# The opening's second shift and scale columns summed together, with new orders on VectorE and GpSimd

## The diff under test

The second half's shift and scale columns (`PAIRED`) are no longer four pieces of 512 rows by 512 columns each of one kind, but four pieces of 256 rows with 512 columns of both kinds, side by side in the slot. Each piece is loaded by two transfers, so its semaphore counts 32. VectorE multiplies and adds 1024 columns in one instruction, over both accumulators, two instructions for a piece; TensorE's reductions of both wait for the last of the four pieces. VectorE makes each half's part of hT before it writes the low part of that half's s piece (`between`), and only the low part of hT comes after it. At the turn to layer 1 the low part of s piece 1 is written ahead of block 1's hT and that of q piece 0 behind it; for the turn inside layer 0 nothing changes. GpSimd clears `qz` for layer 1 after the dense step's last `sil` instead of its fourth. The filler products go from 8 to 5 and from 15 to 5.

```diff
@@ -370,6 +370,12 @@
             at0 = (layer * 6 + kind) * KC + k
             return vec[:, 1, at0:at0 + n]
 
+        PAIRED = ada_order[2:4]
+
+        def pair_part(key):
+
+            return 2 * PAIRED.index(key[:4]) + key[4]
+
         def raw3(slot, w=HALF):
             return raw[:, slot, :].rearrange("p (k n) -> p k n", n=HALF)[:, :, 0:w]
 
@@ -380,10 +386,15 @@
             w = P * dense_tiles(key[2]) if key[0] == "ffn" else HALF
             return t[:, slot, :].rearrange("p (k n) -> p k n", n=HALF)[:, :, 0:w]
 
+        def landings(n):
+
+            twice = [m for key, m in raw_at.items() if key[:4] in PAIRED and m <= n and m % RAW == n % RAW]
+            return 16 * (n // RAW + 1 + len(twice))
+
         def arrived(eng, key):
 
             n = raw_at[key]
-            eng.wait_ge(landed[n % RAW], 16 * (n // RAW + 1))
+            eng.wait_ge(landed[n % RAW], landings(n))
             return n % RAW
 
         def write_hi(act, key):
@@ -522,6 +533,12 @@
                 if n >= RAW:
                     sp.wait_ge(raw_used, n - RAW + 1)
                 dst = raw3(n % RAW) if key[0] == "ada" else shaped(raw, n % RAW, key)
+                if key[:4] in PAIRED:
+                    a = 2 * P * pair_part(key)
+                    both = w_ada[0, a:a + 2 * P, PAIRED[0][2] * D:(PAIRED[0][2] + 2) * D].rearrange("(k p) (c n) -> p k c n", p=P, c=2)
+                    for c in range(2):
+                        sp.dma_start(dst[:, c:4:2, :], both[:, :, c, HALF:D]).then_inc(landed[n % RAW], 16)
+                    return
                 sp.dma_start(dst, source(key).rearrange("(k p) n -> p k n", p=P)).then_inc(landed[n % RAW], 16)
 
             sp.dma_start(vec_raw[0:KC, 0, :], rows0["c"][0]).then_inc(c_landed, 16)
@@ -974,7 +991,7 @@
                 turn_inverses(L * NR + POST_MIX)
                 if L == 0:
                     pool.wait_ge(pv_ps, 2)
-                    pool.wait_ge(sil_ready, SD - 2)
+                    pool.wait_ge(sil_ready, SD)
                     query_rows()
                     turn_inverses(POST_FFN)
 
@@ -1004,6 +1021,25 @@
             dve.wait_ge(vecT, 1)
             V.tensor_copy(vec[:, 0, 0:KC], bank(0)[:, 0:KC]).then_inc(vec_ready, 1)
 
+            def pair_sum(key):
+
+                acc = ada_acc[:, :, :].rearrange("p c n -> p (c n)")
+                j = pair_part(key)
+                if j == 0:
+                    dve.wait_ge(ada_out, 2)
+                w = raw3(arrived(dve, key))
+                for k in range(2):
+                    both = w[:, 2 * k:2 * k + 2, :].rearrange("p c n -> p (c n)")
+                    kc = 2 * j + k
+                    if kc == 0:
+                        link(V.tensor_scalar(acc, both, c_act[:, 0:1], None, ALU.mult))
+                    else:
+                        ins = V.scalar_tensor_tensor(acc, both, c_act[:, kc:kc + 1], acc, ALU.mult, ALU.add)
+                        if k == 0:
+                            link(ins)
+                ins.then_inc(raw_used, 1)
+                dve.wait_ge(raw_used, raw_at[key] + 1)
+
             def ada_sum(key):
 
                 n = ada_order.index(key[:4])
@@ -1012,6 +1048,9 @@
                     dve.wait_ge(c_ready, 1)
                 if n >= 2 and h == 0:
                     dve.wait_ge(ada_out, n - 1)
+                if key[:4] in PAIRED:
+                    pair_sum(key)
+                    return
                 acc = ada_acc[:, n % 2, :]
                 w = raw3(arrived(dve, key))
                 for k in range(KC // 2):
@@ -1083,7 +1122,7 @@
                 dve.wait_ge(rstd_ready, place_of(request, i))
                 V.tensor_scalar(xn[:, i, :], x_sb[:, i, :], rstd[:, request, i:i + 1], None, ALU.mult).then_inc(xn_ready, 1)
 
-            def input_parts(n, scale_bias, ps_ready, banks=(0, 1, 2, 3), split=True, parts=range(4)):
+            def input_parts(n, scale_bias, ps_ready, banks=(0, 1, 2, 3), split=True, parts=range(4), between=None):
 
                 for b in parts:
                     if b in ACT_BANKS:
@@ -1093,6 +1132,8 @@
                             l = V.tensor_scalar(hT[:, kc, :], bank(banks[b + 1])[:, (kc % 2) * T:(kc % 2 + 1) * T], scale, bias, ALU.mult,
                                                 *(() if bias is None else (ALU.add,)))
                         l.then_inc(hTf_dve, 1)
+                        if between is not None:
+                            between()
                     if not split:
                         continue
                     dve.wait_ge(hT_hi_ready, 4 * n + b + 1)
@@ -1154,7 +1195,7 @@
                         if between is not None and j == 0:
                             between()
 
-            def turn_over(n, request, which, ys, entry, scale_bias, ps_ready, first, chunks_done, keys):
+            def turn_over(n, request, which, ys, entry, scale_bias, ps_ready, first, chunks_done, ahead, behind_it):
 
                 dve.wait_ge(ada_done, finished[0])
                 weighted(request, which, 0, ys, tmp)
@@ -1165,9 +1206,9 @@
                 renewed(request, 1, tmp, n)
                 dve.wait_ge(ada_done, chunks_done)
                 block_parts(entry, 0, scale_bias, ps_ready, first, between=lambda: normed(request, 1))
-                advance(*keys[0])
-                advance(*keys[1])
+                advance(*ahead)
                 block_parts(entry, 1, scale_bias, ps_ready, first)
+                advance(*behind_it)
 
             for L in range(DEPTH):
                 if L == 0:
@@ -1177,10 +1218,11 @@
                     V.tensor_copy(vec[:, 1, 0:NB], bank(1)[:, P:P + NB]).then_inc(vec_ready, 1)
                     advance(*ada(0, "scale_mix")[0], 1)
                     for half in range(2):
-                        advance("in", 0, "s", half)
+                        advance(*ada(0, "scale_mix")[half], 1)
                         finish(2 * (half + 1))
                         dve.wait_ge(ada_done, 2 * (half + 1))
-                        input_parts(0, modulation(0, 0), (xT_ready, 0), parts=range(2 * half, 2 * half + 2))
+                        input_parts(0, modulation(0, 0), (xT_ready, 0), parts=range(2 * half, 2 * half + 2),
+                                    between=lambda: advance("in", 0, "s", half))
                 chunks = mixer_ada[L]
                 numbers = [ada_order.index(k) for k in chunks]
                 advance("in", L, "q", 1)
@@ -1254,7 +1296,7 @@
                 if L == 0:
                     advance("ffn", "gate", 0, 0)
                     turn_over(0, POST_MIX, 0, [bank(b, 2) for b in Y_MIX], 2, modulation(0, 1), 4, MIX_T[0], FFN_DONE,
-                              (("ffn", "gate", 0, 1), ("ffn", "up", 0, 0)))
+                              ("ffn", "up", 0, 0), ("ffn", "up", 0, 0))
                     order = ffn_order(SD, lambda s: dense_tiles(s) // 2)
                     for j, (kind, s, h) in enumerate(order):
                         if (kind, s, h) == ("up", 1, 0):
@@ -1272,7 +1314,7 @@
                     finish(DENSE_DONE)
                     advance("in", 1, "s", 0)
                     turn_over(1, POST_FFN, 1, [bank(4 + 2 * i, 2) for i in range(NT)], 3, modulation(1, 0), 8, 0, DENSE_DONE,
-                              (("in", 1, "s", 1), ("in", 1, "q", 0)))
+                              ("in", 1, "s", 1), ("in", 1, "q", 0))
 
             def token_lo(i):
 
@@ -1416,7 +1458,7 @@
                     with dve.If(size == 0):
                         n1 = N1 + (e + 1) * PIECES
                         for i in range(RAW):
-                            dve.wait_ge(landed[(n1 + i) % RAW], 16 * ((n1 + i) // RAW))
+                            dve.wait_ge(landed[(n1 + i) % RAW], landings(n1 + i - RAW))
                         dve.wait_ge(ye_hi_ready, result_part(E + e, 1))
                         dve.wait_ge(scat_ps, NT * (E + e + 1))
                         V.nop().then_inc(raw_used, PIECES)
@@ -1460,7 +1502,8 @@
 
                 n = nada[0]
                 nada[0] += 1
-                pe.wait_ge(raw_used, raw_at[ada_order[n] + (1,)] + 1)
+                last = PAIRED[1] if ada_order[n] in PAIRED else ada_order[n]
+                pe.wait_ge(raw_used, raw_at[last + (1,)] + 1)
                 if n >= 2:
                     pe.wait_ge(ada_done, n - 1)
                 acc = ada_acc[:, n % 2, :]
@@ -1596,7 +1639,7 @@
                     pe.wait_ge(vec_ready, 2)
                     first_transposed()
                     ada_reduce()
-                    keep_busy(("in", 0, "s", 0), 6, 8)
+                    keep_busy(("in", 0, "s", 0), 6, 5)
                 else:
                     pe.wait_ge(ada_done, nada[0])
 
@@ -1632,7 +1675,7 @@
                     heads("q", Q_FIRST, 0)
                     for _ in range(2):
                         ada_reduce()
-                    keep_busy(("in", 0, "s", 1), 7, 15)
+                    keep_busy(("in", 0, "s", 1), 7, 5)
                     project("s", S_FIRST, 1, entry)
```

## The program it belongs to

```python
c_act = jax.nn.silu(c)
for l in range(DEPTH):
    mod = jnp.einsum('bd,dm->bm', c_act, w_ada[l]) + b_ada[l]      # 1024 x 6144 weights
    sh_m, sc_m, gt_m, sh_f, sc_f, gt_f = [m[:, None, :] for m in jnp.split(mod, N_MOD, axis=-1)]
    h = rmsnorm(x, g_pre_mix[l]) * (1.0 + sc_m) + sh_m
    y = token_mixer(h, w_in[l], ...)        # q, k, v, u, s projections, attention, spatial gating, w_out
    x = x + (1.0 + gt_m) * rmsnorm(y, g_post_mix[l])
    h = rmsnorm(x, g_pre_ffn[l]) * (1.0 + sc_f) + sh_f
    y = swiglu(h, ...) if l % 2 == 0 else moe_swiglu(h, ...)       # dense, then top 2 of 8 experts
    x = x + (1.0 + gt_f) * rmsnorm(y, g_post_ffn[l])
```

## Where the time went without the edit

| | |
|---|---|
| time, median of 3 | 1472.41 us (1472.32 to 1472.55) |
| the profiled execution | 1472.57 us, span 1470.8 us |
| TensorE busy (products) | 1429.4 us, 97% |
| VectorE busy | 1254.3 us, 85% |
| ScalarE busy | 961.6 us, 65% |
| GpSimd busy | 33.4 us, 2% |
| read from HBM | 471.54 MB, 321 GB/s over the span |
| chain that ended last | PE 85%, DVE 9%, ACT 3%, issue 2%, DMA 1% |
| 28 to 43 us | PE busy 12.15, DVE 14.44 of 15.00 us, clock 1.00, 366 GB/s |
| 43 to 49 us | PE busy 6.00, DVE 4.46 of 6.00 us, clock 0.72, 372 GB/s |
| 49 to 54 us | PE busy 5.00, DVE 2.29 of 5.00 us, clock 1.00, 396 GB/s |

### Profiler output for the unedited kernel

One profiled execution on the slowest core, in us unless ns is written; L12 is line 12 of the kernel. 1 busy time (PEld: TensorE's weight loads), 2 busy tenths in 40 slices (PEclk: granted clock), 3 DMA queues, 4 the chain that ended last, 5 costly groups with the idle time before them and its releaser, 6 DMA issues.

```text
span 1470.8 us, 17256 instructions
## 1 busy us (share of the span) xinstructions
PE 1429.4 (97%) x6960; PEld 1193.8 (81%) x6960; DVE 1254.3 (85%) x982; ACT 961.6 (65%) x813; POOL 33.4 (2%) x51
## 2 busy tenths in 40 slices
PE   5999999999999999999999999999999999999996
PEld 4888788787988888888888888888888888888884
DVE  6788787866788988988898898888889889889886
ACT  3566633335656777777777777767777777777773
POOL 1200000100001000000000000000000000000000
PEclk9999999999999999999999999999999999999998
DMA  9988588775675699999999999999999999999992
GB/s 351 334 287 301 188 282 294 279 256 190 228 261 201 238 365 382 356 371 377 341 355 360 377 367 366 374 333 361 371 378 368 362 364 335 360 375 372 360 376 89
DMA packets 212103, 473.79 MB, mean 322 GB/s; under 512 B 10881, under 2 KB 15145, under 8 KB 212017
## 3 DMA queue, kind: packets, MB, share of 16 engines
q1 hardware_dynamic: 205648, 468.83, 88.6%
q10 hardware_dynamic: 6368, 3.79, 0.9%
HBM read 471.54 MB, written 1.05 MB: 321 GB/s over the span
## 4 chain that ended last, share of the span: by engine, by line
PE 85%; DVE 9%; ACT 3%; issue 2%; DMA 1%; SPq 0%; ACTq 0%; POOL 0%; DVEq 0%; POOLq 0%
PE ps L1498 24%; PE ps L1500 24%; PE ps L1499 24%; DVE ada_acc L1026 4%; DVE w_lo L401 2%; PE ps L1590 2%; PE ps L1519 2%; PE ps L1524 2%; PE ps L1515 2%; DMA raw<-in_w_in_dram 1%; ACT scratch L766 1%; PE ps L1558 1%; ACT scratch L600 1%; PE ps L1841 1%; PE ps L1681 1%
## 5 line engine op out<-in xcount | busy, mean ns | idle before, releaser
L401 DVE TENSOR_TENSOR w_lo<-raw,w_hi 128x2048 fp32r<-128x2048 f32 (+1 forms) x399 | 906.7, 2279 | 120.1 <-ACT w_hi L395 117.1
L395 ACT ACTIVATE w_hi<-raw 128x2048 fp32r<-128x2048 f32 (+1 forms) x399 | 760.5, 1909 | 218.0 <-PE ps L1500 193.9
L1498 PE MATMUL ps<-w_hi,hT_hi 128*128 128x512 f32 (+1 forms) x1096 | 426.3, 389 | 0.5 <-DVE w_lo L401 0.5
L1500 PE MATMUL ps<-w_hi,hT_lo 128*128 128x512 f32 (+1 forms) x1096 | 423.5, 386 | 0.0
L1499 PE MATMUL ps<-w_lo,hT_hi 128*128 128x512 f32 (+1 forms) x1096 | 423.2, 386 | 0.0
L1498 PEld LDWEIGHTS ps<-w_hi,hT_hi 128*128 128x128 f32 x1096 | 205.9, 188 | 43.3 <-DVE w_lo L401 1.5
L1500 PEld LDWEIGHTS ps<-w_hi,hT_lo 128*128 128x128 f32 x1096 | 205.9, 188 | 42.0
L1499 PEld LDWEIGHTS ps<-w_lo,hT_hi 128*128 128x128 f32 x1096 | 206.0, 188 | 40.8
L1498 PE MATMUL ps<-w_hi,actT_hi 128*128 128x512 f32 x536 | 214.2, 400 | 1.7 <-DVE w_lo L401 1.7
L1500 PE MATMUL ps<-w_hi,actT_lo 128*128 128x512 f32 x536 | 209.3, 391 | 0.0
L1499 PE MATMUL ps<-w_lo,actT_hi 128*128 128x512 f32 x536 | 209.1, 390 | 0.0
(11 more groups left out here) (200 smaller groups left out, 1031.1 us busy)
## 6 DMA issues: line engine op xcount, KB each, us to landing
raw<-in_w_gate_up_exp_dram SPq DMA_DIRECT2D x224, 1024.0 KB, 7.4
raw<-in_w_down_exp_dram SPq DMA_DIRECT2D x112, 1024.0 KB, 7.4
raw<-in_w_ada_dram SPq DMA_DIRECT2D x48, 1024.0 KB, 5.4
raw<-in_w_in_dram SPq DMA_DIRECT2D x20, 1024.0 KB, 6.0
raw<-in_w_gate_up_dense_dram SPq DMA_DIRECT2D x20, 1024.0 KB, 6.6
raw<-in_w_down_dense_dram SPq DMA_DIRECT2D x11, 1024.0 KB, 4.9
raw<-in_w_out_dram SPq DMA_DIRECT2D x8, 1024.0 KB, 5.2
raw<-in_w_gate_up_dense_dram SPq DMA_DIRECT2D x4, 512.0 KB, 4.2
```

The lines of the kernel that those rows point to most:

```text
L395: act.activation(shaped(w_hi, m % STAGED, key), shaped(raw, slot, key), ACT.Copy).then_inc(hi_ready, 1)
L401: nc.vector.tensor_tensor(shaped(w_lo, m % STAGED, key), shaped(raw, n % RAW, key), shaped(w_hi, m % STAGED, key).bitcast(F32), ALU.subtra ...
L1498: mm(dst, s_hi, m_hi, start=start, stop=False, skip_group_check=True)
L1500: return mm(dst, s_lo, m_hi, start=False, stop=last, skip_group_check=True)
```

## Measured

Run time stayed within half a per cent, down by 0.44%.

The changed kernel takes 1465.99 us (median of 5 runs, 1464.51 to 1466.6) against 1472.41 us: ratio 0.9956, 95% interval 0.9945 to 0.9966. The profiled executions took 1464.54 us and 1472.57 us, with spans of 1462.8 and 1470.8 us, so the two traces differ by 8.0 us and the medians by 6.4. The traced execution of the changed kernel is the second fastest of its five; what may lie between 8.0 and 6.4 is taken up behind the experiments.

The account below looks back on a forecast made before the run. The prediction took the opening as bound by the weight stream and VectorE, with TensorE waiting for the modulation. 1472.4 - 5.0 (opening) - 1.7 (turn) = 1465.7 us, plus 0.4 for small losses: 1466.1 us, between 1463.8 and 1469.6.

Parts of the forecast that it names:

- Shorter sums: Opening: sixteen VectorE sums of 512 columns become eight of 1024 at about 1.30 us each, roughly 12 us becoming 10.
- the stream of weights as the floor: Opening: last pair piece lands near 36.5 us, so its two sums end near 39.1 us, not 42.45.
- The opening worth 5.0 us: Opening: the s products start near 43.5 us instead of 48.53, then are held a little; 5.0 us taken.
- The two halves of the opening: Opening: low parts moved off the path ahead of hT (first one 2.29 us), and shorter sums (roughly 12 us to 10).
- The turn worth 1.7 us: Turn to layer 1: one low part, 2.2 us, moves behind block 1's hT; TensorE must finish block 0, so 1.7 us.
- GpSimd's later clearing worth nothing: Ahead of the turn to layer 1: GpSimd's later clearing fits into idle time and gains nothing.
- The strongest way to the other side: Opening: fewer fillers keep TensorE's clock low and two-part pieces land later, eating the 6 us: 1473.5 us; no separate chance given.
- The gain carries to the end: Behind opening and turn: TensorE's or VectorE's chain and a six-piece ring filled ahead should carry the gain to the end.

## Afterwards

### Why the prediction was right, and where it was wrong

**The main cause.** The kernel is 6.4 us faster in the median and 8.0 us in the traces for three reasons at three places, each shown by undoing it alone; traced and timed once more, the changed kernel was 7.1 us faster in the median. In the opening, sums of 1024 columns, hT made ahead of the low part, and five fillers in place of fifteen together bring everything forward by 3.5 us, and none gives much without the others: with the pairs alone taken out the start of the later work (the transposes of the spatial weights) moved from 65.55 to 68.22 us, with the order alone undone to 68.82, with the fillers alone put back to 67.87, where the kernel before has 69.05. At the turn to layer 1, one low part behind block 1's hT brings 1.8 us: with the old order put back, the stretch from the last act transposes to the forget products was 60.7 us instead of 58.9. In the dense step, GpSimd's clearing no longer falls on VectorE's sums, 1.9 us: with the clearing put back they took 1.45 + 6.84 us instead of 0.48 + 5.48, and the stretch between two pairs of reductions 37.5 instead of 35.6 us. Some 0.7 us of the traces' difference are traced to no part of the change: 0.45 came between 69 and 239 us and 0.3 behind layer 1's start.

**The time.** The forecast was 1466.1 us, and it measured 1465.99. That nearness is partly luck: one term was 1.5 us too large, one of 1.9 us was called nothing, and part of what the traces gained isn't in the median.

**Shorter sums: right in size, and near in time for another reason.** The prediction took 1.30 us for a sum of 1024 columns from a like operation elsewhere; they took 1.28, and all eight took 9.9 us where sixteen had taken 11.9. It put the end of the last at 39.1 us; it was 39.41. But it took the stream of weights as the floor there, with the last pair piece landing near 36.5 us, and this wasn't so: VectorE had work without a break from 27.22 to 39.41 us and waited for no piece, and with sums of 512 columns it ended at 41.9. The end was VectorE's own, and that the two came out 0.3 us apart is luck.

**The opening worth 5.0 us: the term that was mis-sized.** It measured 3.5. The prediction let the s products start near 43.5 us and run at full clock; they started at 44.39 and their first pass took 2.61 us instead of the 1.98 of before. Of the 1.5 us, 0.9 are the later start and 0.6 the slow pass (2.45 us to the next pass instead of 1.82). The start splits further. The sums ended 0.3 us later than forecast, and the way from them over reductions, modulation and hT to the products took 4.6 us and not the 4.4 of the forecast; this alone would have let the products start at 44.0. The other 0.4 are the fillers, which the prediction had nowhere on the way: they wait for the high part of the second s piece, whose landing (39.33 us before) it had read as a floor for VectorE's sums only. The piece landed at 40.21, its high part was ready at 42.1, and five fillers held the products until 44.39. This last part differs between executions: in the changed kernel's second trace the sums ended at 39.91 us and the products, at 44.51, waited 0.25 us for hT and not for the fillers. Five fillers are thus about as long as the wait that they cover. The slow pass is a change of place: behind TensorE's wait of 1.78 us for the sums the granted clock was 0.78 in 43 to 49 us, as it had been 0.72 before the change behind a wait of 2.25 us, but now the first pass of real products falls into the slow stretch and not the fillers. The piece landed at 40.1 to 40.5 us in all six traces with the new order and at 39.3 to 39.4 in the two with the old one, whether paired or not. ScalarE's loads of the spatial weights, which follow the first half's hT, are then issued 2.4 us earlier (23.96 instead of 26.36 us); that they delay the piece was not tried.

**The two halves of the opening add up: wrong in kind.** The prediction named the moved low part and the shorter sums as gains of their own. Neither is worth much alone. With sums of 512 columns and the new order 0.8 us were left, and with pairs and the old order 0.2. The third part, fewer fillers, it had counted only as a risk: with 8 and 15 fillers and the rest changed 1.2 us were left. Without the pairs VectorE's sums end at 41.9 us and set the start; with pairs but the old order VectorE waits for the high part of the s piece, and its 2.3 us low part stands between the sums and hT. In both, TensorE's wait was longer (2.25 us for the sums, and 2.40 us for hT), and the clock was lower in 43 to 49 us: 0.50 and 0.57 against 0.78. About 1.0 and 1.6 us of these two shortfalls are the slower passes, so with a few more fillers either part alone might have kept more; that was not tried.

**The turn worth 1.7 us: right.** It measured 1.8, from the mechanism named: TensorE's wait of 1.54 us ahead of block 1 is gone, and it goes over from block 0 to block 1 as soon as it is done with it.

**GpSimd's later clearing worth nothing: wrong.** The prediction asked only whether the clearing had time where it was moved to, and not what it ran against where it had stood. It ran against VectorE, which was on the chain that ended last: in the trace of before stood a product of 1.40 us, elsewhere 0.5, and two sums of 1.46 and 1.44 us beside neighbours of 0.76. With the clearing put back in the changed kernel they were as slow again, and the stretch was 1.9 us longer. The Trainium skill, page "SBUF — State Buffer", section "Who interferes with whom", says that VectorE and GpSimd share a pair of ports, that this pair is an exclusive lock, and that an instruction of VectorE with two inputs in SBUF contends with one of GpSimd that reads SBUF. The trace agrees that they contend: each of the two sums beside a select of GpSimd (2.53 us for two) is 0.7 us longer. It doesn't show a block for the whole of the other's instruction: the first sum started 0.16 us into a select of about 1.27 us, so a full block would have cost it about 1.1 us by these spans (an estimate, as GpSimd's spans are rough). The plain product beside the memset, with one input in SBUF, is also 0.9 us longer. In its new place the clearing still slows VectorE: two low parts took 5.36 us in place of 4.69, beside two selects of 6.04 us in place of 2.53. They lie behind 3.0 us of VectorE's waiting, and cost nothing: the changed kernel was 5.9 us ahead at the transposes before them (313.83 against 319.72 us) and still 5.9 us ahead at VectorE's first mean square of the turn behind them (338.84 against 344.74).

**The strongest way to the other side** was, in the prediction, a clock lost for want of fillers, and pieces in two parts landing later. The clock was lost for one pass only, 0.6 us. Put back to 8 and 15, the fillers made the opening 2.3 us longer, although the first pass then ran in 1.99 us. Without the pairs the second s piece landed no earlier. The clock does decide between executions, but elsewhere: in one execution of the changed kernel it fell from 1.00 to 0.50 at about 105 us and stayed there until 115, which cost 4 us; another had 1.00 over the whole of that stretch. Of the five timed executions three had taken 1466.0 to 1466.6 us at a mean clock of 0.993 to 0.994 and two 1464.5 at 0.996. This is where most of the difference between 8.0 us in the traces and 6.4 in the medians can lie; those executions left no trace, so it isn't shown for them. The variant with sums of 512 columns also had a fall there (0.50 in 112 to 114 us). Twenty-eight timed executions of the kernel before on one chip scatter too, from 1469.5 to 1476.84 us at mean clocks of 0.997 to 0.991. Whether the change makes such a fall more or less likely stays open.

**The gain carries to the end: right.** It was 7.7 us at layer 1's forget products and 8.0 at the end, though the DMA engines are 99 to 100% busy in the experts: the chain there is TensorE's.

### What to carry to other kernels

Before calling a background job on GpSimd free, look at the durations of VectorE's instructions beside it: an instruction of twice the time of its like is the sign, as 1.46 us beside 0.76 here, and the job belongs where VectorE waits anyway. When several waits meet within two microseconds (sums, a landing, fillers), shortening one alone can be worth little, as here, and their gains don't add; follow every input of the instruction that starts the next stage, fillers among them. A filler must be shorter than the wait that it covers, or it becomes that wait.

### What was not expected of the hardware

- One kernel's clock differed between executions with the same instructions: 48 products of 64 columns took 5.55 us at clock 1.00 in one and 8.10 us in another, where the clock fell to 0.50 while TensorE was busy 2.00 of 2.00 us in the rows around the fall. The Trainium skill, page "TensorE: Matmul & The Clock Gate", section "What's actually happening", says of the slow products after a start that their number differs between runs of one kernel. These two executions show such a difference too, though in the middle of the kernel and at a fall.
- A piece of 1 MB loaded by two transfers, each with two-kilobyte rows of one kind, was no later than one loaded by a single transfer: the piece behind four such pairs landed at 39.38 us with pairs and 39.33 without, in the old order, and in the new order at 40.52 without pairs and at 40.1 to 40.4 in five traces with them.
